# A rebuilt order of work in an eight-core hybrid encoder: feed-forward products, SSD and HGRN seams, and the split of the weights' low parts

## What was changed

- Five instead of two gate and up tiles are computed plainly at the start, the first two tiles are interleaved as halves of a block arrive, and the down tiles of a group are put one or two at a time behind the pairs of the next group. The products after this use two places for the gated values, one of them in memory that the row constants take later.
- Ring tiles and token tiles start with the products of the high weights and wait for the low part only then. SSD ring tiles read 536 columns in two runs of 268, so that the ends of the ring come with the tile and not by two operations of VectorE.
- The low parts of the blocks of SSD, of the projections and of the second feed-forward go to VectorE whole; in the pairs all but the first block do.
- In SSD, the decay matrices go from GpSimd to ScalarE, the weighting of the chunks from GpSimd to VectorE (out of PSUM, between the taps of the convolution), one of two multiplications of the scores to ScalarE; two PSUM banks of exponents become one. In HGRN, each head's output is computed with five matmuls of 128 columns instead of three of 256. One more raw place is used for weights.

```diff
...
-FF_GROUPS = ((0, 6), (6, 12), (12, 17), (17, 22))
+FF_GROUPS = ((0, 5), (5, 11), (11, 16), (16, 22))
...
+DOWNS_AFTER = ((1, 1, 2, 1, 1, 2), (1, 2, 1, 2, 2), (1, 1, 2, 1, 1, 2))
...
-PLAIN = 2
-SUMS = [x for _, x in PRODUCTS if x[0] == "t"]
-
-SUM_HIGHS = ["t1", "t3", "t2", "t4"]
+PLAIN = 5
+SUM_ORDER = ["t1", "t3", "t2", "t4"]
...
-    for q, (a, b) in enumerate(FF_GROUPS):
-        ahead = 1 if q + 1 < len(FF_GROUPS) else 0
-        for j in range(a + (1 if q else 0), b + ahead):
-            if j >= PLAIN:
-                pair(j)
-            else:
-                tile("gate1", j, 1)
-                tile("up1", j, 1)
-            if j == 0:
-                step("norm1")
-            if j == 2:
-                step("bounds")
-        for d in range(KT):
-            tile("down1", (q, d), 1, (b - a) * P)
+    for j in range(PLAIN):
+        tile("gate1", j, 1)
+        tile("up1", j, 1)
+        if j == 0:
+            step("norm1")
+        if j == 2:
+            step("bounds")
+
+    def down(q, d):
+        a, b = FF_GROUPS[q]
+        tile("down1", (q, d), 1, (b - a) * P)
+    for q, downs in enumerate(DOWNS_AFTER):
+        d = 0
+        for j, n in zip(range(*FF_GROUPS[q + 1]), downs):
+            pair(j)
+            for _ in range(n):
+                down(q, d)
+                d += 1
+    for d in range(KT):
+        down(len(FF_GROUPS) - 1, d)
     own = lambda kind, n: tile(kind, n, KT // TK)
...
-STEP_BANKS = {"norm1": 2, "norm2": 3, "q_turn": 2, "turn_h": 2, "dt_turn": 1, "dt_sums": 1, "ssd1": 4, "ssd2": 4, "ssd3": 1, "ssd4": 2,
+STEP_BANKS = {"norm1": 2, "norm2": 3, "q_turn": 2, "turn_h": 2, "dt_turn": 1, "dt_sums": 1, "ssd1": 4, "ssd2": 3, "ssd3": 1, "ssd4": 2,
...
-POOL_ALONE = (("ga", 0, 1), ("pa", 1, 3), ("wo", 0, 1), ("gate2", 0, 1))
-DVE_ALONE = (("ga", 1, 3), ("gate1", 0, 0), ("up1", 0, 0), ("up1", 1, 0))
+POOL_ALONE = (("wo", 0, 1), ("gate2", 0, 1))
+DVE_ALONE = (("gate1", 0, 0), ("up1", 0, 0), ("gate1", 1, 0), ("up1", 1, 0))
+
+
+HALF_BLOCK, LAG = BLK // 2, 4
+SSD_TILES = ("ssd", "dt", "hq", "z", "hg", "ga")
+LATE_KINDS = ("pa", "pb", "wo", "gb", "gate2", "up2", "last2", "down2")
 
 
 def low_on_dve(block):
 
-    kind, _, b, _ = block
+    kind, arg, b, n = block
     if block[:3] in DVE_ALONE:
         return BLK
+    if kind in SSD_TILES or (kind, arg) == ("gb", 0):
+        return n
     if block[:3] in POOL_ALONE:
         return 0
-    return 11 * (BLK // 16) if kind in TOKEN_KINDS else QW if (kind, b) == ("pair", 3) else 0
+    if kind in LATE_KINDS:
+        return BLK
+    return 11 * (BLK // 16) if kind in TOKEN_KINDS else block[3] if kind == "pair" and b else 0
 
 
 LOW_DVE = [low_on_dve(block) for block in BLOCKS]
...
+                early = ready is None and part is None
                 part = part or (0, k)
                 if part[0] == 0:
-                    wait_low(pe, b)
+                    if early:
+                        pe.wait_ge(w_hi, b + 1)
+                    else:
+                        low_ready(pe, b)
...
+                order = [(i, n) for ns in ((0, 1), (2,)) for i in range(*part) for n in ns] if early else [(i, n) for i in range(*part) for n in range(3)]
+                for i, n in order:
+                    if ready and n == 0:
...
+                    if early and (i, n) == (0, 2):
+                        wait_low(pe, b)
+                    w, x = ((whi, hi), (whi, lo), (wlo, hi))[n]
+                    for u, c, bank in segs:
+                        mm = pe.matmul(s[0:m, BANK * bank:BANK * bank + c], w[b % RING][:, m * i:m * (i + 1)], x(i, u, u + c),
+                                       start=(i == 0 and n == 0), stop=(i == k - 1 and n == 2))
                 if part[1] == k:
...
+            def first_tiles():
+
+                x_ready = lambda i: pe.wait_ge(xl_ok, i + 1)
+                for i in range(KT + LAG):
+                    if i < KT:
+                        if i == LAG:
+                            wait_low(pe, 0)
+                        ring_tile(0, x_hi, x_lo, FULL, ready=x_ready, part=(i, i + 1), low_ready=lambda eng, b: eng.wait_ge(half_lo, 1))
+                    if i >= LAG:
+                        ring_tile(1, x_hi, x_lo, FULL, part=(i - LAG, i - LAG + 1))
+
...
-                    for n, (x, w, ready) in enumerate(((hi, whi, hi_ready), (hi, wlo, None), (lo, whi, lo_ready))):
+                    pe.wait_ge(w_hi, b + 1)
+                    terms = ((hi, whi, hi_ready), (hi, wlo, None), (lo, whi, lo_ready))
+                    for n, (x, w, ready) in enumerate(terms if lo_ready else (terms[0], terms[2], terms[1])):
+                        if w is wlo:
...
+                    a = aux_open(u + 2)
                     for d in range(2):
                         pe.wait_ge(rseg_ok, 2 * (2 * arg + d + 1))
-                        a = aux_open(u + 2 + d)
-
                         hi, lo = rseg_parts[d]
-                        pe.matmul(a[:, :], strict_r[:, d, :], hi, start=True, stop=False)
-                        pe.matmul(a[:, :], strict_r[:, d, :], lo, start=False, stop=True).then_inc(aux_done, 1)
+                        pe.matmul(a[:, :], strict_r[:, d, :], hi, start=(d == 0), stop=False)
+                        mm = pe.matmul(a[:, :], strict_r[:, d, :], lo, start=False, stop=(d == 1))
+                    mm.then_inc(aux_done, 1)
                 elif name == "ssd3":
...
-                    pe.matmul(a[:, 0:2 * P], hm["am"][2][:, :], hm["vt"][:, 0, :].unsqueeze(1).broadcast_to([P, 2, P]), start=True, stop=False)
-                    pe.matmul(a[:, 0:2 * P], ex[:, EB_F:EB_F + P], s[:, 0:2, :], start=False, stop=False)
-                    pe.matmul(a[:, 0:2 * P], ex[:, EB_B:EB_B + P], s[:, 2:4, :], start=False, stop=True).then_inc(aux_done, 1)
+                    pe.matmul(a[:, 0:P], hm["am"][2][:, :], hm["vt"][:, 0, :], start=True, stop=False, skip_group_check=True)
+                    for n, c in ((0, 0), (2, 0), (1, 1), (3, 1)):
...
+        raw_sq = scope(over_squares)
...
+        def a_part(j, n):
+
+            where, k = A_SLOT[j]
+            if where == "own":
+                return (f["ah"], f["al"])[n][:, k, :]
+            return a_row[n][:, k, :]
...
+                        elif a[1] < 3:
+                            if a == (0, 1):
+                                pe.wait_ge(x_ends, 2)
+                            ring_tile(arg, ring_hi, ring_lo, ROUND)
...
+            def decays(g, d):
+
+                act.wait_ge(dt_ok, 4)
+                for part, da in zip(rseg_parts[d], da_parts):
+                    for h in range(HPG):
+                        c = HEADS * d + HPG * g + h
+                        ins = act.activation(part[:, h, :], incl[d], ACT.Copy, scale=da[:, c:c + 1].bitcast(F32))
+                    ins.then_inc(rseg_ok, 1)
...
+            def weighted(g, w, c, n, dst=None):
+
+                k = CHUNKS[c][1]
+                u = USE["ssd1", g] + c if c < 4 else USE["ssd2", g]
+                a = aux_in(u)
+                dve.wait_ge(*aux_read(u))
+                if c == 0:
+                    dve.tensor_tensor(heads(ssd["xd"][:, :], HPG, PD), heads(a[:, 0:2 * P], HPG, PD), wide(row[:, RD + HPG * g:RD + HPG * (g + 1)], HPG, PD), mul).then_inc(xd_ok, 1)
+                else:
+                    scale = m["wd"][0:k, w, HPG * g:HPG * (g + 1)].unsqueeze(2).broadcast_to([k, HPG, PD])
+                    dve.tensor_tensor(heads(ssd["xw"][n][0:k, :], HPG, PD), heads(a[0:k, 0:2 * P], HPG, PD), scale, mul).then_inc(xw_ok, 1)
+
...
+                    if g and q == 0 and k < 3:
+                        if (g, k) != (1, 1):
+                            chunks_read(g - 1, k - 1)
+                        if k == 2:
+                            chunks_read(g - 1, 2)
+                            low_until(ahead)
+                    elif g and q == 1 and k < 4:
+                        if k == 1:
+                            scores_read(g - 1)
+                        elif k == 2:
+                            chunks_read(g - 1, 3)
+                        else:
+                            low_until(ahead)
+                    elif g and q == 2:
+                        if k == 1:
+                            low_until(ahead)
+                        elif k < 4:
+                            scores_weighted(g - 1, k - 2)
+                            if k == 3:
+                                low_until(ahead + 1)
+                    elif i == 2:
+                        low_until(ahead + k + 1)
+                    elif k == 1:
+                        low_until(ahead + (q == 3))
                 ins.then_inc(conv_ok, 1)
...
+                    follows = kind == "pair" and a + 1 < FT
+                    if kind == "pair":
+                        low_until(TILES[arg][3])
                         pair_reads(a, 1)
-                        sum_low("t4")
-                        for n in (1, 2):
-                            pair_sum(a + 1, n)
```

(140 more changed lines are left out.)

438 lines of the change are left out of this document (265 added, 173 removed).

## The computation

```python
def encoder_trunk(x, meta_tokens, ...):
    h = jnp.concatenate([meta, x], axis=1)
    h = h + 0.5 * swiglu(rmsnorm(h, ffn1_norm), ffn1_w_gate_up, ffn1_w_down)      # D_MODEL 1024, D_FF 2816
    h = h + hybrid_mixer(rmsnorm(h, mix_norm), w_in, ...)
    h = h + 0.5 * swiglu(rmsnorm(h, ffn2_norm), ffn2_w_gate_up, ffn2_w_down)
    return rmsnorm(h, final_norm)[:, N_META:]

def hybrid_mixer(h, w_in, ...):
    z, xbc, dt_raw, hq, hf, hi, hg, gates = jnp.split(h @ w_in, ...)
    branch_a = ssd_branch(z, xbc, dt_raw, ...) @ ssd_w_proj      # depthwise conv, SiLU, chunked scan both ways
    branch_b = hgrn2_branch(hq, hf, hi, hg, ...) @ hg_w_proj     # gated linear recurrence both ways
    ga, gb = jnp.split(jax.nn.sigmoid(gates), 2, axis=-1)
    return (ga * branch_a + gb * branch_b) @ w_out
```

## The kernel as it stood

| what | value |
|---|---|
| time, median of 3 runs | 974.05 us (973.64 to 974.49) |
| profiled execution, time of its slowest core and its span | 983.2 us (core 6) |
| spans of the 8 cores in it | 967.2 to 983.2 us |
| mean granted TensorE clock of the cores in it | 0.934 to 0.976 |
| busy on core 6: TensorE, VectorE, ScalarE, GpSimd | 893.8, 724.9, 489.7, 605.1 us |
| HBM read | 129.12 MB, mean 132 GB/s |

### Profiler output for the unedited kernel

One profiled execution on the slowest core, in us unless ns is written; L12 is line 12 of the kernel. 1 busy time (PEld: TensorE's weight loads), 2 busy tenths in 40 slices (PEclk: granted clock), 3 DMA queues, 4 the chain that ended last, 5 costly groups with the idle time before them and its releaser, 6 DMA issues. The chain is left out here.

```text
span 983.2 us, 15361 instructions; the slowest of 8 cores (967.2 to 983.2 us)
## 1 busy us (share of the span) xinstructions
PE 893.8 (91%) x5917; PEld 814.0 (83%) x5917; DVE 724.9 (74%) x954; ACT 489.7 (50%) x699; POOL 605.1 (62%) x414
## 2 busy tenths in 40 slices
PE   5778999889988998997989788799999999889997
PEld 5778999889988998996878686599999998667775
DVE  7998528972597287568999999646444457999997
ACT  6533324432343244455633445646445557668775
POOL 6556637663665366434556474936554455779996
PEclk9999999999999999999889999878888899999999
DMA  8162322224122421433713234652221224899993
GB/s 253 43 198 70 113 76 87 81 86 135 43 79 81 121 79 54 116 123 108 214 65 129 84 110 133 188 171 87 65 65 66 82 69 135 257 335 315 341 321 135
DMA packets 37655, 130.63 MB, mean 133 GB/s; under 512 B 4176, under 2 KB 4432, under 8 KB 37456
## 3 DMA queue, kind: packets, MB, share of 16 engines
q1 hardware_dynamic: 37584, 129.66, 41.6%
HBM read 129.12 MB, written 0.52 MB: 132 GB/s over the span
## 5 line engine op out<-in xcount | busy, mean ns | idle before, releaser
L1707 POOL TENSOR_TENSOR wlo<-raw,whi 128x320 fp32r<-128x320 f32 (+4 forms) x263 | 421.8, 1621 | 305.9 <-ACT whi L888 305.7
L888 ACT ACTIVATE whi<-raw 128x1024 fp32r<-128x1024 f32 (+3 forms) x267 | 241.3, 924 | 126.3 <-PE slot L566 47.7
L566 PE MATMUL slot<-x_parts,whi 128*128 128x266 f32 (+2 forms) x1184 | 211.9, 301 | 12.5 <-DVE x_parts L1212 9.7
L566 PEld LDWEIGHTS slot<-x_parts,whi 128*128 128x128 f32 (+1 forms) x1184 | 178.6, 202 | 15.7 <-issue 12.5
L1181 DVE TENSOR_TENSOR wlo<-raw,whi 128x704 fp32r<-128x704 f32 (+1 forms) x129 | 174.9, 1394 | 13.6 <-ACT whi L888 12.8
L566 PE MATMUL slot<-x_parts,wlo 128*128 128x266 f32 (+2 forms) x592 | 132.2, 297 | 0.0
L566 PEld LDWEIGHTS slot<-x_parts,wlo 128*128 128x128 f32 (+1 forms) x592 | 100.9, 202 | 0.2
L616 PE MATMUL slot<-x_parts,whi 128*128 128x266 f32 x480 | 94.5, 294 | 1.1 <-POOL wlo L1707 0.7
L1707 POOL TENSOR_TENSOR wlo<-s,whi 128x512 fp32r<-128x512 f32 (+1 forms) x40 | 81.9, 2063 | 8.5 <-ACT whi L888 8.5
L888 ACT ACTIVATE whi<-s 128x512 fp32r<-128x512 f32 (+1 forms) x60 | 46.5, 775 | 67.6 <-DVE s L1260 60.7
L616 PEld LDWEIGHTS slot<-x_parts,whi 128*128 128x128 f32 x480 | 78.8, 198 | 1.4 <-issue 1.4
(11 more groups left out here) (305 smaller groups left out, 1881.7 us busy)
## 6 DMA issues: line engine op xcount, KB each, us to landing
raw<-w_all SPq DMA_DIRECT2D x198, 512.0 KB, 5.3
raw<-w_core SPq DMA_DIRECT2D x16, 512.0 KB, 4.5
raw<-w_all SPq DMA_DIRECT2D x16, 384.0 KB, 3.4
raw<-w_all SPq DMA_DIRECT2D x16, 320.0 KB, 2.9
h<-x_in SPq DMA_DIRECT2D x8, 266.0 KB, 6.9
row<-rvec SPq DMA_DIRECT2D x1, 2088.0 KB, 11.8
mat<-cmat SPq DMA_DIRECT2D x1, 576.0 KB, 4.4
y_own<-y SPq DMA_DIRECT2D x2, 256.0 KB, 2.4
```

The costliest lines, as they stand in the source:

```text
L566: mm = pe.matmul(s[0:m, BANK * bank:BANK * bank + c], w[b % RING][:, m * i:m * (i + 1)], x(i, u, u + c), start=(i == 0 and n == 0), stop=( ...
L888: ins = act.activation(whi[b % RING][:, c], src, ACT.Copy)
L1707: ins = pool.tensor_tensor(wlo[b % RING][:, v], src[:, v.start - c.start:], whi[b % RING][:, v].bitcast(F32), ALU.subtract)
```

## Timing with the edit

Change in run time: -8.4%.

The changed kernel takes 891.33 us (median of 4 runs, 889.67 to 898.52) against 974.27 us: a ratio of 0.9164, 95% interval 0.9124 to 0.9204, or 83 us less. The forecast was 917 us with a range of 899 to 938, so the direction was right and the size was not. Some executions are slower at a lower granted clock on the cores of one die: the ratios leave them out, the medians hold them.

What follows compares the result with a forecast made beforehand. TensorE was taken to bound most of the kernel where its stream is unbroken, with VectorE setting the pace in SSD. Sum: 974 - 24 + 4 - 5 - 22 - 8 - 2 = 917 us, range 899 to 938.

Steps and rivals of the forecast that it cites:

- Down tiles between the pairs, 24 us off: First feed-forward: TensorE waits 27.3 us for VectorE's combinations inside pairs; down tiles between them give VectorE room, saving 24 us.
- Three more plain tile pairs, 4 us back: First feed-forward: three more plain pairs cost 12 matmuls each over the seven-product form, 0.122 us each, adding 4 us.
- the start, 5 us off: Kernel start: one wait for the tokens' parts is 9.7 us; interleaving the first tiles saves about 5 us.
- SSD, 22 of 29 us: SSD stage: VectorE sets the pace; shorter operations beside a nearly idle GpSimd pay for added work; 22 of 29 idle us go.
- HGRN, 2 us: HGRN stage: its shorter outputs save 2 us.
- The last stage, 8 us: Kernel end: whole low parts take an estimated 1.28 us against 1.56, but DMA is busy 0.88, so about 8 us go.
- The strongest way to the other side: Last 80 blocks: VectorE stays near 1.56 us per 704 columns, costing some 60 us, ending near 980; slower overall given 0.04.

## Looking back

### Why the forecast had the direction right and the gain too small

The forecast was 57 us off 974, ending at 917 with a range of 899 to 938; 83 came, ending at 891.3. On core 4, which spent no long stretch at a low clock, the first feed-forward saved 39.1 us where the terms of the sum make 25, SSD 30.4 where 22 were taken, HGRN 12.1 where 2 were taken, and the last stage 5.3 where 8 were taken.

The main cause of the gain is that TensorE's stream no longer breaks on VectorE, by a different means in each of the two large stages. In the first feed-forward it is the order: with the down tiles put back in rows of eight (and VectorE's and ScalarE's operations ordered to suit) the stage took 31 to 34 us longer and the kernel 24 (915.3 us). With two low parts of each pair put back on GpSimd, which was then as busy as before, it took only 7.8 us longer. In SSD it is GpSimd's absence: with the old split of the low parts put back in this stage alone it took 19.7 us longer, though VectorE had fewer columns to do. Loading GpSimd in the changed kernel with work that nobody waits for cost 34.5 us in the first feed-forward, 15.6 in SSD and 12 in the last stage, of which up to 5.7 are waits for GpSimd's own delayed low parts. These shares overlap and are not to be added.

The step that failed is the way the gains were read. The pairs and SSD were priced by TensorE's idle time alone, and HGRN, which has nearly none, by its shorter outputs alone, with nothing for another change of its products.

- "Down tiles between the pairs, 24 us off." The mechanism was right and the size too small: about 32 us. The term was read from the 27.3 us of TensorE's waits in the pairs. Counting matmuls on core 4 from 100 to 380 us gives more: 2,045 before against 2,265 after, 26.8 us, where the idle time of before was 19. The granted clock before dropped to 0.91 or 0.92 in several 20-us slices with pairs (on core 4 from 160, 280 and 360 us) and is 1.00 from 100 to 420 us in the changed kernel.
- "Three more plain tile pairs, 4 us back; the start, 5 us off." On core 4, 368 matmuls instead of 280 had started by 60 us, 88 at 0.122 us or 10.7 us. With the 4.4 us for the 36 added products this leaves 6 us where the forecast left 1. The run with the down tiles in rows of eight keeps the new start, and its first feed-forward ends at 416 to 421 us where most cores of the kernel before ended at 426 or 427. Those 5 to 10 us agree, but they hold the new split of the low parts too.
- "SSD, 22 of 29 us." 30.4 us went on core 4. TensorE's idle time in the stage fell from 28.3 to 8.8 us, 19.5 and so close to the 22. Its busy time fell from 195.7 to 184.2 us for about the same number of matmuls, 11.5 us that the sum had at nothing. The run with the old split of the low parts in this stage had 7.6 us of busy time and 12.4 of idle time more than the changed kernel, at a granted clock of 0.94 against 0.97, so a broken stream costs both. The balance on VectorE was off as well: shorter operations were to pay for the added work and no more, but its busy time fell from 194.5 to 157.7 us. The 64 convolution taps alone fell from 70.1 to 42.5 us, and were back at 61.4 with the old split. The other 11 us of the stage (seams, products of the highs first, work moved to ScalarE) were not taken apart. The Trainium skill, "SBUF — State Buffer", section "SBUF: two separate sides", says that GpSimd and VectorE share one pair of ports as an exclusive lock, that a VectorE operation in a two-port mode, or with two inputs in SBUF beside a GpSimd operation that reads SBUF, needs it, and that the loser waits for the whole instruction. The traces agree: taps with two inputs in SBUF took 1,095 ns on average beside GpSimd and 663 without it, the longest 2,886 and 775, and reads out of PSUM of about the same size 705 and 709.
- "HGRN, 2 us." 12.1 came. This is the term that missed by most for its size. The change also lets the products of the ring's tail (20 places beside four chunks of 128) take all 128 partitions, filled with zeros, and the sum had nothing for it. Undone alone, it costs 5.7 us (0.77 us per head, as the rows of the products say, is 6.2). The output products went from 1.29 to 0.81 us per head, 3.8 us for eight, where the forecast had 2; the group of products right behind them went from 0.44 to 0.58 us and takes 1.1 of it back. One head took 20.57 us from start to start before and 19.41 after, 9.3 us in eight. The remaining 2.8 us lie outside these repeats and were not traced.
- "The last stage, 8 us." 5.3 us came on core 4, 6.5 by the medians of the cores. The whole low part took 1.22 us, near the estimate of 1.28, and sharing it as before cost about 4 us of the stage. The bound by the weights' DMA fits: it is busy 0.93 of the stage and 1.00 from 760 to 860 us on the slowest core.
- The strongest way to the other side, that VectorE's subtraction stays at 1.56 us per 704 columns without GpSimd, did not happen.

The range was too narrow because these idle times were taken for the whole price of a broken stream, and because the 174 us of HGRN with TensorE nearly always busy were taken to hold nothing but work that has to be.

### What to carry to other kernels

- Where VectorE sets the pace, look at what GpSimd does beside it before counting VectorE's work: moving work to GpSimd to relieve VectorE can cost VectorE more than it saves, as the 20 us in SSD show. Compare VectorE's operations that work in SBUF alone with those that read PSUM: here only the first varied with GpSimd's load.
- Tiles with much TensorE work and little VectorE work belong between those with the reverse, not in a row of their own: about 32 us here for an order that changes no product. Giving GpSimd's work to VectorE was worth 8 us more in that order.
- The price of breaks in a stream is read from the count of matmuls in equal windows, not from the idle time alone; and a stretch where TensorE is always busy still deserves a look at small products of odd shapes.

### What the runs showed of the hardware

- Matmuls on 20 partitions are dearer than the same on 128 filled with zeros, when they stand among full ones: a group of 12 small products, four of them on 20 partitions, took 1.91 us against 1.34, and the next pair 0.63 against 0.43, in full precision (fp32). The duration of a single one of the four was 321 ns at the median against 275. The Trainium skill, "TensorE: Matmul & The Clock Gate", section "Why this matters for your kernels", has a single matmul over 32 rows take the same time as over 128; for these the measurement says otherwise. Which part of it is the product itself and which the change between shapes was not tried.
- The granted clock falls to 0.81 for 150 us or so, on neighbouring pairs of cores, and not on the whole die: core 2 had 0.99 from 440 to 600 us in the changed kernel, where cores 0 and 1 had 0.81. In the profiled execution of the kernel before it struck cores 2 and 3 from 300 to 440 us (7 to 8 us lost in the first feed-forward) and cores 6 and 7 in HGRN (13.6 us lost); in that of the changed kernel it struck cores 0 and 1 in SSD (6 to 7 us lost). A break in TensorE's work is not enough for it. The kernel before had the same one at 620 us on cores 6 and 4, with TensorE busy 14.7 of 20 us on both, and then went on as below, first core 6 and then core 4 (stretch, its length, busy us of PE, PEld, DVE, ACT and POOL with their instructions, clock, DMA share, GB/s). Why it struck the one and not the other stays open.

```profile
620.00:640.00 20.00, 14.66 (x54) 10.15 (x55) 11.50 (x11) 12.16 (x15) 20.00 (x16) 0.78 0.57 175
640.00:660.00 20.00, 20.00 (x127) 18.12 (x126) 9.08 (x15) 9.44 (x13) 6.59 (x4) 0.78 0.54 160
660.00:680.00 20.00, 20.00 (x141) 19.26 (x140) 12.88 (x24) 12.61 (x18) 12.65 (x11) 0.81 0.40 130
```

```profile
620.00:640.00 20.00, 14.71 (x53) 9.96 (x50) 10.06 (x10) 11.21 (x14) 19.52 (x15) 0.77 0.45 143
640.00:660.00 20.00, 20.00 (x150) 18.68 (x149) 10.76 (x19) 10.80 (x14) 6.35 (x4) 0.97 0.64 198
660.00:680.00 20.00, 18.38 (x144) 17.59 (x143) 14.01 (x21) 11.15 (x16) 14.20 (x11) 1.00 0.31 93
```
